# Re-ordering the table functions of the last recurrent tile, and moving small first-tile and sample-tile work to VectorE

**Profile.** One profiled execution on the slowest core, in us unless ns is written; L12 is line 12 of the kernel. 1 busy time (PEld: TensorE's weight loads), 2 busy tenths in 40 slices (PEclk: granted clock), 3 DMA queues, 4 the chain that ended last, 5 costly groups with the idle time before them and its releaser, 6 DMA issues.

```text
span 1737.6 us, 35664 instructions; the slowest of 8 cores (1728.8 to 1737.6 us)
## 1 busy us (share of the span) xinstructions
PE 1650.4 (95%) x10879; PEld 1052.6 (61%) x10879; DVE 1267.9 (73%) x2604; ACT 950.3 (55%) x1918; POOL 643.8 (37%) x1101
## 2 busy tenths in 40 slices
PE   5899989999999999999988999999999999999996
PEld 2566655666666666666544556656666666666655
DVE  4676666987767676777767877888776777677786
ACT  4877779644444444466655453864444444565756
POOL 1444447432111111136866654722111111254543
PEclk9899999999999999999999999999999999999998
DMA  8710040073212121210094000133440404001112
GB/s 158 169 56 2 2 79 1 3 133 69 44 31 48 27 49 25 43 20 1 11 164 79 2 1 1 27 63 66 78 73 2 74 1 74 2 5 38 39 48 101
DMA packets 24074, 82.96 MB, mean 48 GB/s; under 512 B 1872, under 2 KB 15504, under 8 KB 18128
## 3 DMA queue, kind: packets, MB, share of 16 engines
q0 software_dynamic: 9712, 59.16, 19.9%
q1 hardware_dynamic: 13200, 20.32, 3.5%
q10 hardware_dynamic: 976, 1.21, 0.3%
HBM read 129.81 MB, written 10.03 MB: 80 GB/s over the span
## 4 chain that ended last, share of the span: by engine, by line
PE 76%; DVE 7%; issue 5%; ACT 5%; POOL 4%; DMA 2%; DVEq 0%; ACTq 0%; POOLq 0%; SPq 0%
PE PS L583 76%; DVE SB L567 3%; POOL SB L542 3%; DVE SB L542 3%; ACT SB L531 2%; ACT L531 1%; DMA SB<-xT 1%; DVE SB L558 1%; ACT SB L572 1%; ACT PS L531 1%; DMA SB<-lru_w_a 0%; DMA SB<-lru_w_x_in 0%; POOL SB L558 0%; DVE SB L1363 0%; POOL SB L556 0%
## 5 line engine op out<-in xcount | busy, mean ns | idle before, releaser
L583 PE MATMUL PS<-SB 128*128 128x352 bf16 (+5 forms) x10879 | 1650.4, 313 | 79.3 <-ACT SB L531 36.2
L583 PEld LDWEIGHTS PS<-SB 128*128 128x128 bf16 x10879 | 1052.6, 98 | 676.9 <-issue 124.3
L567 DVE SCALAR_TENSOR_TENSOR SB<-SB 128x352 f32<-128x352 f32 (+1 forms) x708 | 398.0, 582 | 219.4 <-ACT SB L572 192.4
L542 POOL TENSOR_TENSOR SB<-SB 128x352 f32<-128x352 f32 (+12 forms) x457 | 437.1, 971 | 304.0 <-PE PS L583 103.2
L542 DVE TENSOR_TENSOR SB<-SB,PS 128x352 f32<-128x352 f32 (+3 forms) x960 | 458.2, 513 | 71.4 <-PE PS L583 54.0
L531 ACT ACTIVATE SB<-PS,SB 128x352 f32<-128x352 f32 (+1 forms) x432 | 256.7, 616 | 349.9 <-PE PS L583 336.1
L531 ACT ACTIVATE SB<-SB 128x352 f32<-128x352 f32 (+6 forms) x646 | 309.5, 505 | 236.5 <-DVE SB L567 136.4
L574 POOL COPY SB<-SB 128x2 f32<-128x2 f32 (+2 forms) x456 | 142.5, 317 | 623.3 <-ACT SB L572 446.9
L567 DVE SCALAR_TENSOR_TENSOR SB<-SB,PS 128x352 bf16<-128x352 f32 (+6 forms) x448 | 222.9, 546 | 92.6 <-ACT PS L531 50.1
L531 ACT ACT_TABLE_LOAD x111 | 142.4, 1283 | 56.3 <-PE PS L583 37.8
L572 ACT ACTIVATE SB<-PS 128x352 f32<-128x352 f32 (+7 forms) x408 | 159.8, 408 | 23.6 <-PE PS L583 12.2
(11 more groups left out here) (27 smaller groups left out, 55.8 us busy)
## 6 DMA issues: line engine op xcount, KB each, us to landing
SB<-ffn_w_up POOLq DMA_DIRECT2D x24, 1024.0 KB, 11.6
SB<-ffn_w_down POOLq DMA_DIRECT2D x12, 1024.0 KB, 9.1
SB<-xT SPq DMA_DIRECT2D x10, 704.0 KB, 9.0
yT<-SB SPq DMA_DIRECT2D x10, 704.0 KB, 3.3
SB<-ple_w_gate POOLq DMA_DIRECT2D x2, 2048.0 KB, 19.1
SB<-gm_w_in POOLq DMA_DIRECT2D x2, 2048.0 KB, 21.4
SB<-lru_w_x_in POOLq DMA_DIRECT2D x4, 512.0 KB, 10.5
SB<-lru_w_g_in POOLq DMA_DIRECT2D x2, 1024.0 KB, 19.8
```

Of the source, the lines that this page charges most:

```text
L542: emit(eng, lambda e: e.tensor_tensor(out=out.ap, in0=a.ap, in1=b.ap, op=op), R=[a, b], W=[out], cost=c)
L567: emit("dve", lambda e: e.scalar_tensor_tensor(out=out.ap, in0=a.ap, scalar=sa, in1=b.ap, op0=op0, op1=op1), R=rr, W=[out], cost=c)
L583: emit("pe", lambda e: e.matmul(ps.ap, lhsT=lhsT.ap, rhs=rhs.ap, start=start, stop=stop), R=[lhsT, rhs], W=[ps], cost=max(0.05, 0.000427 * ...
```

**Starting point.**

- median of 3 runs (lowest): 1739.13 us (1738.28 us)
- profiled execution, its time: 1739.17 us
- span of the slowest core in it: 1737.6 us
- TensorE matmul busy: 1650.4 us, 95%
- VectorE, ScalarE, GpSimd busy: 73%, 55%, 37%
- table loads on ScalarE: 111, 142.4 us
- chain of waits, share of TensorE: 76%

**Reference program.**

```python
def lru_mixer(xn, h0, conv_past, ...):
    gate, xb = jnp.split(xn @ w_in, 2, axis=-1)
    xc, conv_tail = causal_dwconv(xb, conv_past, conv_w, conv_b)
    r = sigmoid(block_diag_linear(xc, w_a, b_a))
    i = sigmoid(block_diag_linear(xc, w_x, b_x))
    log_a = -8.0 * r * softplus(-lam)
    a, mult = exp(log_a), sqrt(-expm1(2.0 * log_a))
    h = scan(h_t = a_t * h_{t-1} + mult_t * i_t * xc_t)
    return (gelu(gate) * h) @ w_out, h[:, -1], conv_tail

# layer 0
h = h + lru_mixer(rmsnorm(h), ...)
h = h + conv_ffn(rmsnorm(h), ...)
h = h + sigmoid(rmsnorm(h) @ w_gate) * (p @ w_proj)
```

**Modification.** It does six things. The load of `lru_w_a` waits for half of the second input tile where it waited for all of it. The square and clamp of `exp_step` go from GpSimd to VectorE for tile 0, and for every second chunk of tile 5. The copies out of `xb_group` go from ScalarE to VectorE for tile 5. Tile 5's gelus are ordered behind its exps (before: behind square roots), its square roots behind its gelus; six of its eight gate groups are listed after the output projections of tile 4. In the background list the norm of tile 3 comes ahead of the last tile's chain, with squares alternating between ScalarE and GpSimd. The chain's listing is finished when the fourth tile of the feed-forward block is reached.

```diff
-        load("pool", lw_a.all(), kp(w_la, KC), K("lwa"), hblock(0, 8, TN, TN))
+        load("pool", lw_a.all(), kp(w_la, KC), K("lwa"), hblock(0, 4, TN, TN))
...
     xb_group:
-            cp(xb.v((3, 3 + npr)), sub(ps, 0, npr), eng="act")
+            cp(xb.v((3, 3 + npr)), sub(ps, 0, npr), eng="dve" if ns else "act")
             if ns:
-                cp(OLC.v(c, 0), sub(ps, npr - 3, npr), eng="act")
+                cp(OLC.v(c, 0), sub(ps, npr - 3, npr))
...
-                cp(xs.v(None, (3, 7)), p3, eng="act")
-                cp(OLC.v(c, (1, 17)), V(p3.ap[:, :, 1:4], p3.bufs), eng="act")
+                cp(xs.v(None, (3, 7)), p3)
+                cp(OLC.v(c, (1, 17)), V(p3.ap[:, :, 1:4], p3.bufs))
...
-        def gate_group(ti, c):
+        def gate_group(ti, c, behind="sqrt"):
...
-            keep("gelu", act(gg[(ti + 1) % 2][c].v((0, n)), ps, AF.Gelu_apprx_tanh, order=phase("sqrt")))
+            keep("gelu", act(gg[(ti + 1) % 2][c].v((0, n)), ps, AF.Gelu_apprx_tanh, order=phase(behind)))
...
     exp_step:
-            tt(m, a, a, ALU.mult, eng="pool")
-            ts(m, m, 1.0, ALU.min, 0.0, ALU.max, eng="pool")
+            eng = "dve" if ti == 0 or ti == 5 and c % 2 else "pool"
+            tt(m, a, a, ALU.mult, eng=eng)
+            ts(m, m, 1.0, ALU.min, 0.0, ALU.max, eng=eng)
...
     sqrt_step:
-            keep("sqrt", act(m, m, AF.Sqrt, bias=0.25, scale=-0.25, order=phase("exp", "rstd")))
+            keep("sqrt", act(m, m, AF.Sqrt, bias=0.25, scale=-0.25, order=phase("gelu") if ti == 5 else phase("exp", "rstd")))
...
         for c in range(KC):
-            gate_group(5, c)
+            if c < 2:
+                gate_group(5, c, "exp")
             out_group(4, c)
+            tick()
+        for c in range(2, KC):
+            gate_group(5, c, "exp")
             tick()
...
-        bg.append(("xn2", xn_norm("nf0", 2, None, "pool", False)))
+        bg.append(("xn2", xn_norm("nf0", 2, None, ["act", "pool"] * 4, False)))
+        bg.append(("xn3", xn_norm("nf0", 3, None, ["act", "pool"] * 4, False)))
         bg.append(("tail", lru_tail()))
-        bg.append(("xn3", xn_norm("nf0", 3, None, "pool", False)))
-        bg.append(("xn4", xn_norm("nf0", 4, None, "pool", False)))
+        bg.append(("xn4", xn_norm("nf0", 4, None, ["act", "pool"] * 4, False)))
         bg.append(("out", lru_out()))
-        bg.append(("xn5", xn_norm("nf0", 5, None, "pool", False)))
+        bg.append(("xn5", xn_norm("nf0", 5, None, ["act", "pool"] * 4, False)))
...
                         if ti == 3:
+                            finish("tail")
                             load("sp", fcs.all(), ...)
```

**After the run.** The edit hardly moved the run time (-0.34%).

The changed kernel takes 1733.16 us (median of 6 runs, lowest 1731.29) against 1739.1 us. The ratio is 0.9966, 95% interval 0.995 to 0.9982: a gain of 5.9 us, clear of the noise and half of the 12 us that were forecast. The profiled execution took 1732.79 us, its slowest core spans 1731.2 us.

A forecast was written before the change was run, and what follows sets the result against it. TensorE, its matmuls busy for 95% of the span, was taken to bound the kernel. Gains of 7, 4 and 1 us sum to 12 us: 1739 less 12 is 1727 us, range 1714 to 1738.

The forecast's parts named there:

- the first tiles: First tiles and 60 to 72 us: 2 us from the lru_w_a load, 3 from waits, 2 from clock; 7 us.
- the other two places: Last tile, 4 us forecast, and start of the feed-forward block, 1 us forecast.
- The last tile: Last tile: gain on TensorE's 3.87 us wait for ScalarE and its clock of 0.83, VectorE having room; 4 us.
- The start of the feed-forward block: Start of that block: fewer ScalarE table loads, but TensorE's 2.47 us wait is for VectorE, which gets more squares; 1 us.
- The table loads that the forecast counted on: Start of the feed-forward block: ordering by table saves ScalarE several table loads, within that place's 1 us.
- The way in which it could go wrong: Last tile's chain late for its output projection, feed-forward block waits some 15 us, first tiles give little; about 1745 us.

**Why the prediction was right about the places and wrong about the time.**

**The main cause.** The lead below is how much earlier TensorE starts its n-th matmul than in the kernel before, as a median over the cores. The change won 14.2 us of lead by 318 us and gave 10.7 us back by 379 us; with 2.5 us that came later, 5.9 us are left where 12 us were forecast. Of the loss, 5.6 us come from one small load. The re-ordered last tile finishes its output projection earlier; that frees the memory for the next weight slice; its 3 MB are issued from 340 us on instead of 359 us, 7 us ahead of the 384 KB convolution state instead of 13 us behind it. The state then takes 17.4 us to land instead of 4.1 us, and TensorE waits 3.03 us for it at 365 us. The granted clock of TensorE falls behind that wait, from 2.4 GHz to 1.2 GHz, in every core (0.91 over 355 to 375 us in the slowest). Two runs show that this is the cause: with the state's load issued at 325 us, and with the weights held until the state had landed, the wait and the clock drop are gone, and the lead stays at 8.85 and 8.61 us instead of falling to 3.46. The state also stood in its queue behind a store of small packets; what that alone adds was not tried.

**The steps that failed.** The forecast put the first tiles at 7 us, which gave about 2.7, and it put a new wait in the feed-forward block at nothing, where 10.7 us were lost. That the three gains together, 14.2 us, came near the 12 us is luck: the first tiles gave 4 us less than forecast, the other two places 6 us more.

**The first tiles: 7 us forecast, about 2.7 us measured, and 0.4 us in another run.** The forecast counted 2 us for the load of `lru_w_a`, 3 us of waits at 60 to 72 us and 2 us of the slower clock there. All three were too large. The wait of 2.25 us for `lru_w_a` is that of the slowest core; two other cores of the kernel before wait 1.7 and 0.6 us for it, and five do not wait for it at all. This is all that one of the five waits for from 24 to 76 us:

```profile
PE PS L583 <- ACT SB L531: 6.2, 4, 3.3
PE PS L583 <- ACT SB L572: 0.6, 1, 0.6
```

Behind the change the same kind of wait stands at the next load, `lru_w_x`, on four cores (0.3 to 2.8 us, the longest on the slowest core): the load that was brought forward handed the wait on. From the 240th to the 300th matmul, the stretch whose waits and clock were priced, the lead of all five kernels run with this part grew by 2.6 to 3.4 us. TensorE's waits there fell from 4.6 to 2.9 us (median over the cores) and its matmuls themselves from 12.4 to 11.3 us, so that the waits gave 1.7 us of the 3 and the clock 1.1 of the 2. VectorE was not as full of scans as the forecast said: of its 11.31 busy us from 60 to 72 us in the kernel before, scans are 7.1. Ahead of the 240th matmul the same five kernels are 0.2 to 2.2 us behind the kernel before, so the loads' earlier order won nothing there; how much of that is the order and how much the start-up, which differs between runs of the same instructions, stays open.

**The last tile: 4 us forecast, 6.1 us measured.** The mechanism was right. VectorE took the copies, ScalarE reached its tanh at 227.43 us instead of 235.94, the wait of 3.87 us vanished and the clock from 225 to 245 us rose from 0.83 to 1.00. The step came out within 0.05 us in the changed kernel and its four variants, also in the one that has these copies without the new order. The term was undersized: the wait's 3.87 us and what the clock gave nearly add up here. From the 1300th to the 1400th matmul TensorE took 14.9 us instead of 17.8 us without its waits, 2.9 us of the 3.4 us that the clock had cost. (Core by core the step is 6.6 to 7.0 us on five of six cores and 5.3 us on the sixth; 6.1 is the difference of the medians.)

**The start of the feed-forward block: 1 us forecast, 5.2 us won, then 10.7 us lost.** The wait of 2.47 us for VectorE shrank to 0.43 us, although VectorE got more squares, and the clock drop at 293 us went with it; with the other parts of the change alone the wait stays at 2.46 us. The table loads that the forecast counted on were hardly saved: there are 111 in all before and after, and 18 from 217 to 317 us after where there were 20 from 225 to 325 us before. Which part of the new order shortened the wait was not tried. The forecast looked only at the waits that were there, and not at what the earlier end of the last tile sets free.

**The way in which it could go wrong** was said to be that the last chain comes late for its output projection and costs some 15 us. The chain's end came earlier, not later: VectorE's last scan (before, then after) starts 11 us earlier. Since TensorE was 14 us ahead, the projection still waits for the chain's gate products, but only 0.55 us. Most of the trouble came from what the earlier end released.

```profile
338.48 0.95 DVE L1008 TENSOR_TENSOR_SCAN SB<-SB 128x352 f32<-128x352 f32 x1
```

```profile
327.49 1.42 DVE L1009 TENSOR_TENSOR_SCAN SB<-SB 128x352 f32<-128x352 f32 x1
```

**The other 5.1 us of the loss** fell ahead of the state's wait, with 4.0 us of waits from 316 to 346 us of the kernel after: 1.05 us for ScalarE, then in the output projection 0.55 us for gate products on GpSimd and 1.18 us for VectorE, then 0.26, 0.34 and 0.66 us while the small copies of the chain's last values stand in VectorE's queue in front of the sums that free TensorE's output banks. The wait for ScalarE may be one that moved rather than a new one, which was not tested: the kernel before has one of the same length, but 104 matmuls earlier, ahead of the place where the lead was 14.2 us.

```profile
314.82 4.97 PE L583 MATMUL PS<-SB 128*128 128x352 bf16 x32 [1.05 <-ACT SB L531]
```

With the small copies on GpSimd, 1.75 us of the 5.1 us was won back; the rest was only read from the waits and not tested. That the whole loss is due to the new order of the last tile's work, with the squares that moved with it, is shown: the kernel with the other parts of the change alone keeps its lead to 0.25 us through that stretch, and at ratio 0.9943 it is at least as fast as the whole change at 0.9966. The last 2.5 us of the final lead, gained after 380 us where nothing was changed, differ from run to run (1.2 to 3.1 us; 0.8 us by the mean over the cores of the changed kernel) and are not explained.

**What to carry to other kernels.**

When a change lets a stage end earlier, follow what that end releases: a buffer that comes free starts a transfer, and a big transfer that starts early can delay a small one that is needed soon. List small loads that are on somebody's path ahead of anything that waits for low-priority work, and hold bulk loads behind them. Before a wait is put into a sum, look at the other cores: a wait for a load that three of eight cores have, and for different lengths, is no sure term of the kernel's time.

**What the runs showed of the hardware.**

Two queues that are busy at once don't share the DMA engines evenly. From 349 to 359 us of the kernel after, with the state and the o_h store issued on SyncE's queue (q1) and the weights on GpSimd's (q0), the DMA view (packets, MB, share of 16 engines) gives:

```profile
q0 software_dynamic: 202, 1.47, 94.6%
q1 hardware_dynamic: 159, 0.12, 5.3%
```

The queue with the large packets took 18 times the engines' time of the other, with nearly as many packets: 1.47 MB in 202 are about 7.3 KB each, 0.12 MB in 159 about 0.75 KB. The Trainium skill, "DMA: Bandwidth & Descriptors", section "Queues, rings and completion order", says that each DMA engine goes round its queues by whole packets. The trace agrees in so far as neither queue is shut out and the counts are near each other (whether the skill's packet is the one that the profile counts is not shown); it adds that a queue of small transfers then gets little bandwidth, here 0.12 of 1.59 MB.

The small packets are mostly not the state's. By the records of single packets, SyncE's queue moved the 128 packets of 544 bytes of the o_h store from 350 to 358 us, and only then the bulk of the state's, of 3 KB: 16 to 22 in a microsecond from 359 to 363 us, beside 14 to 17 of 8 KB. In the kernel before, with no weights in flight, the store's 128 packets took under 2 us.

A clock drop was not worth the same everywhere. From 60 to 80 us, where TensorE was half idle up to 72 us, the slower clock cost the slowest core 5.1 us before (0.70 over 12 us, 0.81 over 8) and 1.7 us after (0.87 and 0.98); of these 3.4 us its matmuls from the 240th to the 300th got back 1.5 us (12.8 to 11.3 us without the waits). From 225 to 245 us, where TensorE worked on through it, the drop also cost 3.4 us (0.83 over 20 us), and when it was gone the matmuls got back 2.9 us.
